# Last two experts of a layer: other PSUM banks for the last expert, scatter between its down halves, dense opening with two units

## What was changed

- `hidden_turned` of the last expert writes bank `G` instead of `Y`, waits for the last `silu_done` instead of the previous `y_low_done`, and stands between the two halves of the previous expert's down product. Its copy goes to a new buffer `hT_last`.
- The last down product goes to bank `U`. `add` of the expert before stands between its two halves. On ScalarE and VectorE the steps behind the last expert are written out in that order, with two units (`AHEAD`) split between the two outputs.
- `dense_cols` and `dense_turned` open with two units in place of three; `dense_rows` keeps three. VectorE makes the third unit's low part between the low parts of the two halves of the input (`input_low`), also behind the last expert stage, and ScalarE makes three units ahead of the opening in place of four.

```diff
+AHEAD = 2
-LATE = 2
+LATE = 3
...
-        unused_1 = sb("unused_1", [P, 512])
+        hT_last, unused_1 = sb("hT_last", [P, 2, P]), sb("unused_1", [P, 256])
...
-                        for j in range(HEAD):
+                        for j in range(AHEAD):
...
                 def hidden_turned(e):
 
                     pe.wait_ge(hid_ready[m], e + 1)
-                    if e:
+                    if e == NE - 1:
+                        pe.wait_ge(silu_done[m], e + 1)
+                    elif e:
                         pe.wait_ge(y_low_done[m], e)
...
-                        i = pe.transpose(Y[:, P * r:P * r + P], hid[:, P * r:P * r + P], ident[:])
+                        i = pe.transpose((G if e == NE - 1 else Y)[:, P * r:P * r + P], hid[:, P * r:P * r + P], ident[:])
...
-                def down(e):
+                def down(e, j):
 
                     pe.wait_ge(hid_copied[m], e + 1)
...
+                    turned, y = (hT_last, U) if e == NE - 1 else (hT, Y)
+                    w = tile(m, down_at(e) + j)
+                    for r in range(2):
+                        for h in range(2):
+                            i = pe.matmul(y[OWN * h:OWN * h + OWN, :], turned[:, r, OWN * j:OWN * j + OWN], w[:, D * r + 512 * h:D * r + 512 * h + 512],
+                                          start=(j + r == 0), stop=(j + r == 2))
+                    i.then_inc(tiles_used, 1)
...
+                    gate_up(e, 1)
+                    slots_turned(e)
+                    if e:
+                        down(e - 1, 0)
+                        if e == NE - 1:
+                            hidden_turned(e)
+                        down(e - 1, 1)
+                down(NE - 1, 0)
+                add(NE - 2)
+                down(NE - 1, 1)
+                add(NE - 1)
...
# ScalarE
+                output(NE - 2)
+                split(AHEAD)
+                output(NE - 1)
+                split(SPLIT - LATE - AHEAD)
...
# VectorE
-                    tiles_low(act_low, act_high, (f"{m + 1}.xT0", f"{m + 1}.xT1"))
+                    input_low(f"{m + 1}.xT")
...
-                split(SPLIT - HEAD)
+                split(SPLIT - AHEAD - 1)
+
+            def input_low(name):
+
+                for t in range(TT):
+                    if t:
+                        split(1)
+                    tiles_low(act_low, act_high, (f"{name}{t}",), t)
...
+                hidden_copied(NE - 1)
+                output(NE - 2)
+                split(AHEAD)
+                output(NE - 1)
```

More of the change, by code:

```diff
@@ L773, in dense_cols @@
                                 i.then_inc(unit_used, 1)
-                    n += HEAD
-                for j in range(HEAD if head is not None else 0, 4):
+                    n += AHEAD
+                for j in range(AHEAD if head is not None else 0, 4):
                     unit_ready(n)
@@ L1129, in add @@
                                 i.then_inc(sums_done[m], 1)
[L1131 to L1138, removed]
+                for e in range(NE):
+                    if e:
+                        pe.wait_ge(silu_done[m], e)
+                    if e % QUAD == 0:
+                        pe.wait_ge(x_packed[m], GROUPS * (e // QUAD + 1) if e else 1)
+                    gate_up(e, 0)
+                    if e:
                         hidden_turned(e - 1)
@@ L1147, in experts_own @@
                         gather(m, e // QUAD + 1, e % QUAD, PLACES)
[L1148 to L1154, removed]
+                    if e == 0:
+                        pe.wait_ge(x_packed[m], GROUPS)
+                    gate_up(e, 1)
+                    slots_turned(e)
+                    if e:
+                        down(e - 1, 0)
[6 more added lines that the diff above has]
+                add(NE - 1)
             def sums_started(m):
@@ L1554, in experts_own @@
             def experts_own(m):
-                G, Y, PLACES = (ps[:, b, :] for b in (0, 2, 3))
+                G, U, Y, PLACES = (ps[:, b, :] for b in range(4))
                 flat = lambda b: b.rearrange("p b n -> p (b n)")
@@ L1570, in output @@
                     act.wait_ge(gates_copied[m], e + 1)
-                    A(out_high[:], Y, ACT.Copy, scale=slot_gate[:, e % 2:e % 2 + 1]).then_inc(y_high_done[m], 1)
-                for e in range(NE + 2):
+                    A(out_high[:], U if e == NE - 1 else Y, ACT.Copy, scale=slot_gate[:, e % 2:e % 2 + 1]).then_inc(y_high_done[m], 1)
+                for e in range(NE):
                     if e >= 2:
                         output(e - 2)
[L1576 to L1582, removed]
+                    silu(e)
+                    if e < NE - QUAD:
+                        packed(m, e // QUAD + 1, e % QUAD, PLACES)
+                    places_turned(e)
+                output(NE - 2)
+                split(AHEAD)
+                output(NE - 1)
+                split(SPLIT - LATE - AHEAD)
                 if m == DEPTH:
@@ L2076, in experts @@
                     else:
-                        tiles_low(act_low, act_high, ("2.x2T0", "2.x2T1"))
+                        input_low("2.x2T")
                 ended = n, turned, roots, sums_of_squares, means, chain.n
@@ L2081, in experts @@
                     experts_all(m)
-                    split(HEAD)
+                    split(AHEAD)
                     if m < DEPTH:
@@ L2103, in finished @@
                     mix_scaled(1)
-                    tiles_low(act_low, act_high, ("2.xT0", "2.xT1"))
-                split(SPLIT - HEAD)
+                    input_low("2.xT")
+                split(SPLIT - AHEAD - 1)
[4 more added lines that the diff above has]
+                    tiles_low(act_low, act_high, (f"{name}{t}",), t)
             def experts_all(m):
@@ L2122, in experts_own @@
             def experts_own(m):
-                U, Y = ps[:, 1, :], ps[:, 2, :]
+                G, U, Y = (ps[:, b, :] for b in range(3))
                 by_run = lambda v: v.rearrange("q (p r) -> q p r", r=2)
@@ L2132, in hidden_copied @@
                     dve.wait_ge(hid_turned[m], e + 1)
-                    V.tensor_copy(hT[:].rearrange("p r s -> p (r s)"), Y[:, 0:2 * P]).then_inc(hid_copied[m], 1)
+                    dst, src = (hT_last, G) if e == NE - 1 else (hT, Y)
+                    V.tensor_copy(dst[:].rearrange("p r s -> p (r s)"), src[:, 0:2 * P]).then_inc(hid_copied[m], 1)
                 def output(e):
                     dve.wait_ge(y_high_done[m], e + 1)
-                    V.scalar_tensor_tensor(out_low[:], Y, slot_gate[:, e % 2:e % 2 + 1], out_high[:].bitcast(F32), ALU.mult, ALU.subtract).then_inc(y_low_done[m], 1)
+                    V.scalar_tensor_tensor(out_low[:], U if e == NE - 1 else Y, slot_gate[:, e % 2:e % 2 + 1], out_high[:].bitcast(F32), ALU.mult, ALU.subtract).then_inc(y_low_done[m], 1)
                 def slot_gates(e):
@@ L2156, in experts_own @@
                         choose(e // QUAD + 1).then_inc(picks_made[m], 1)
-                    if 0 < e <= NE:
+                    if e:
                         hidden_copied(e - 1)
[L2159 to L2163, removed]
+                    product(e)
+                    slot_gates(e)
+                hidden_copied(NE - 1)
+                output(NE - 2)
+                split(AHEAD)
+                output(NE - 1)
             for l in range(DEPTH):
@@ L2454, in _ @@
             experts(DEPTH)
-            split(SPLIT - HEAD + 10)
+            split(SPLIT - AHEAD - 1 + 10)
             dve.wait_ge(S["moe_added"], TT)
```

## The computation

```python
for e in range(N_EXPERTS):                       # grouped_moe, hier_moe
    h = jax.nn.silu(xt @ w_gate[e]) * (xt @ w_up[e])
    y = y + gate[:, e:e + 1] * (h @ w_down[e])
x = layer_norm(DN_ALPHA * x + h, ln_g[l, 2], ln_b[l, 2])
...
q, k, v, r, a_low, u, v_sgu = split_proj(x @ w_in[l])    # the next dense product
```

## Baseline

| | |
|---|---|
| time, median of 3 runs | 1472.97 us (1471.21 to 1473.91) |
| the profiled execution's own time | 1467.86 us |
| its span in the profile | 1466.1 us |
| mean granted TensorE clock | 0.982 |
| TensorE busy (PE) | 1402.8 us, 96% of the span |
| VectorE (DVE), ScalarE (ACT) busy | 601.6 us, 496.8 us |
| DMA | 422.64 MB, mean 288 GB/s |
| chain that ended last | PE 90%, DVE 5%, ACT 3%, issue 1% |

### One profiled run, no edit

The page is one execution under the profiler, slowest core; times in us unless marked ns, Lnnn a source line. Parts: engine busy times, 40 slices in busy tenths (PEclk is TensorE's granted clock), DMA queues, the critical chain, the costliest instruction groups (busy, mean ns, idle before and its releaser), DMA issues.

```text
span 1466.1 us, 20955 instructions
## 1 busy us (share of the span) xinstructions
PE 1402.8 (96%) x8943; PEld 1006.1 (69%) x8943; DVE 601.6 (41%) x998; ACT 496.8 (34%) x692; POOL 55.7 (4%) x95
## 2 busy tenths in 40 slices
PE   7999999999998999999999999899999999999996
PEld 5788976555555788987655554788787775555545
DVE  4677434111114585645111112657666651111124
ACT  5454434111113644443211111466464431111123
POOL 5000000000001000000000000100000000000000
PEclk9999999999999999998999999999999999999999
DMA  9546458999999545648899999553443669999980
GB/s 324 203 156 212 150 205 342 423 421 421 421 420 345 183 150 182 214 167 309 325 421 421 421 420 412 190 173 116 138 149 110 266 256 399 420 421 421 421 357 30
DMA packets 90804, 422.64 MB, mean 288 GB/s; under 512 B 7069, under 2 KB 7233, under 8 KB 53841
## 3 DMA queue, kind: packets, MB, share of 16 engines
q1 hardware_dynamic: 86528, 407.92, 71.6%
q0 software_dynamic: 4176, 13.30, 2.7%
HBM read 420.15 MB, written 1.05 MB: 287 GB/s over the span
## 4 chain that ended last, share of the span: by engine, by line
PE 90%; DVE 5%; ACT 3%; issue 1%; POOL 0%; DMA 0%; DVEq 0%; POOLq 0%; ACTq 0%
PE ps L1078 23%; PE ps L1114 12%; PE ps L750 5%; PE ps L751 5%; PE ps L755 5%; PE ps L1126 4%; PE ps L800 4%; PE ps L866 4%; PE ps L801 3%; PE ps L805 3%; PE ps L873 3%; PE ps L867 3%; PE ps L995 3%; PE ps L1103 2%; PE ps L913 1%
## 5 line engine op out<-in xcount | busy, mean ns | idle before, releaser
L1822 DVE TENSOR_TENSOR raw_low<-raw,w_high 128x1024 fp32r<-128x1024 f32 x198 | 237.1, 1223 | 168.7 <-ACT w_high L1464 168.0
L1464 ACT ACTIVATE w_high<-raw 128x1024 fp32r<-128x1024 f32 x198 | 206.4, 1057 | 259.8 <-PE ps L755 117.2
L2129 DVE TENSOR_TENSOR hid<-silu_g,ps 128x256 f32<-128x256 f32 x48 | 29.4, 612 | 253.9 <-PE ps L1078 253.9
L750 PE MATMUL ps<-w_high,act_high 128*128 128x512 f32 x272 | 112.1, 412 | 8.4 <-DVE raw_low L1822 3.6
L751 PE MATMUL ps<-raw_low,act_high 128*128 128x512 f32 x272 | 109.7, 403 | 0.0
L2137 DVE SCALAR_TENSOR_TENSOR out_low<-ps,stats,out_high 128x512 fp32r<-128x512 f32 x48 | 36.0, 751 | 171.2 <-ACT out_high L1571 171.2
L755 PE MATMUL ps<-w_high,act_low 128*128 128x512 f32 x272 | 104.3, 397 | 0.0
L1078 PE MATMUL ps<-raw,own_odd 128*64 128x256 f32 x800 | 91.6, 380 | 0.0
L866 PE MATMUL ps<-act_high,w_high 128*128 128x256 f32 x288 | 81.7, 287 | 5.4 <-issue 3.4
L1566 ACT ACTIVATE spread<-ps 128x288 fp32r<-128x288 f32 x48 | 19.7, 411 | 186.7 <-PE ps L1103 186.7
L1571 ACT ACTIVATE out_high<-ps,stats 128x512 fp32r<-128x512 f32 x48 | 33.0, 687 | 146.4 <-PE ps L1114 146.4
(11 more groups left out here) (414 smaller groups left out, 2562.8 us busy)
## 6 DMA issues: line engine op xcount, KB each, us to landing
raw<-in_w_up SPq DMA_DIRECT2D x46, 1024.0 KB, 10.9
raw<-in_w_in SPq DMA_DIRECT2D x44, 1024.0 KB, 9.1
raw<-in_w_gate SPq DMA_DIRECT2D x44, 1024.0 KB, 12.9
raw<-in_w_down SPq DMA_DIRECT2D x41, 1024.0 KB, 17.0
work<-in_w_down SPq DMA_DIRECT2D x23, 1024.0 KB, 19.9
work<-in_w_gate SPq DMA_DIRECT2D x21, 1024.0 KB, 7.7
w_lent<-in_w_gate SPq DMA_DIRECT2D x18, 1024.0 KB, 12.9
w_lent<-in_w_down SPq DMA_DIRECT2D x14, 1024.0 KB, 15.2
```

The lines of the kernel that those rows point to most:

```text
L750: pe.matmul(bank[:, t, :], xh, wh, start=(k == 0), stop=False)
L1464: A(split_unit(n)[0], raw_unit(n), ACT.Copy).then_inc(high_ready, 1)
L1822: V.tensor_tensor(split_unit(n)[1], raw_unit(n), split_unit(n)[0].bitcast(F32), ALU.subtract).then_inc(low_ready, 1)
```

## Expected

The prediction took TensorE to bound the kernel where the change acts, except at the seams. Its terms, 5.0 + 1.4 - 1.2 = 5.2 us less, gave 1467.8 us, between 1465.0 and 1471.2 us.

## Timing with the edit

New time over old: 0.9977, so close to no change.

| | before | with the change |
|---|---|---|
| time, median of 22 runs | 1471.36 us (1464.73 to 1474.15) | 1466.99 us (1462.94 to 1473.90) |
| ratio of times | | 0.9977, 95% interval 0.9966 to 0.9988 |
| span of the profiled execution | 1466.1 us | 1461.7 us |
| TensorE busy in it | 1402.8 us | 1402.4 us |
| span less TensorE's busy time | 63.3 us | 59.3 us |

The kernel is faster by 0.23%, 3.4 us by the ratio (1.8 to 5.0 us) and 4.4 us between the two profiled executions. TensorE's busy time is the same within 0.4 us and its mean clock is equal, so in sum these two executions differ in TensorE's idle time, 4.0 us less. That holds for the sum only: their stretches of lower clock lie at different places and happen to cancel.

The account below looks back on a forecast made before the run.

Parts of the forecast that it names:

- The read-out wait at the stage ends: End of three expert stages: TensorE's wait for the last-but-one down product's read-out goes, 1.7 us each, minus 5.0 us.
- The start of the program: Program start: units come free about 2.4 us earlier, so most of the 1.7 us for nar_low goes, minus 1.4 us.
- The wait behind the last stage: Behind the last expert stage: third unit's 1.22 us low part stands between the input's two low parts, plus 1.2 us.
- The way to the other side: Stage ends: weight tiles not landed, ScalarE's units delay last output; 2.5 us in each, 1476 us; slower 0.04.

Follow-up runs that it names:

- the one with the fillers: The change plus nine filler matmuls of 256 columns on TensorE inside the wait for the input's last low part; ratio to the kernel before 0.9969.

## Looking back

### Why the prediction was right, and where a term was off

**The read-out wait at the stage ends: right, and it is the main cause.** The prediction said that TensorE's 5.0 us of waiting for the read-out of the last down product but one (1.7 us in each of three stages) would vanish, since 1.8 us of the last down product stand in its place. The wait is gone from the trace, and from the last slot product to the last scatter each stage end takes 10.22 us where it took 11.78, 4.7 us in all. With the stage ends changed alone, the dense openings as before and all three units of the opening split ahead of the last output, the kernel took 0.9980 of the time before (0.9962 to 0.9999), 3.7 us less at an equal granted clock, as much as the whole change. With the third unit's low part behind the last output it was only 1.7 us less at an equal clock and 1.0001 by the ratio; in its trace that part lengthens the waits behind the norms of two stages by 1.3 us in all. With the openings changed alone the kernel was slower, 1.0021 (1.0007 to 1.0034), 1.0 us at an equal clock.

**Banks or order.** The banks alone don't do it. With the other banks but the scatter ahead of both down halves the stage end takes 11.41 us and the time is that of before (0.9999). The order without the other banks was not run; by the kernel's waits it could not go ahead, since in one bank the last product would have to wait for the same read-out. The free bank lets the turning and the down product go ahead; the down half is the work that then stands in front of the scatter. The Trainium skill, "PSUM — Partial Sum Buffer", in its summary of rules for kernel authors, advises a different bank where PSUM is read while a matmul runs. The trace shows the use of it: the 1.89 us of down product run in one bank while 0.69 and 0.75 us of read-out run on the other.

**The start of the program: the right mechanism, half the size.** The prediction had the first weight units free 2.4 us sooner and 1.4 us of the wait for `nar_low` gone. The units came free 2.3 us sooner (19.76 in place of 22.05), but the third conversion then waited 1.83 us for its weights to land, until 23.60, and the wait fell only from 1.7 to 1.0 us, 0.7 us less in place of 1.4. The step that failed is the silent one that the weights would be there; the landing of the weights (until 23.60) set the time in place of the free unit (19.76). In the other traces with two units in the opening the wait is 0.8 to 1.5 us, and 2.1 us in the one with the fillers.

**The wait behind the last stage: right.** 1.2 us more was forecast, since a weight unit's low part of 1.22 us moved between the two low parts of the input; TensorE waits 3.97 us in place of 2.83, 1.14 us more. With that part made early again, in a kernel otherwise like the change, the wait was 2.83 us.

**The way to the other side: did not happen.** The prediction named 1476 us, for the case that weights had not landed at the stage ends and cost 2.5 us in each of three in place of the gain. No row stands behind the 2.5 us, and the sum does not come out: 1472.97 us with 7.5 us in place of the 5.0 us gained, and the other two terms (-1.4 and +1.2 us), is 1480.3 us. The weights of the last down product were there: TensorE has no wait on DMA at the stage ends. ScalarE waited 0.34 us for the opening's first weights in the second stage, and had 1.67 us to spare before the last output.

**The sum.** By rows it is -4.7, -0.7 and +1.1 us, -4.3 in all, and the profiled spans differ by -4.4. The forecast was -5.2 us, the times give -3.4 (-5.0 to -1.8), so the forecast change is too large. The forecast time, 1467.8 us, lies 0.8 us above the measured median, and two errors of opposite sign stand in that: it started from 1472.97 us, a median of three executions and 1.6 us above the median of 22, and its change is 0.8 us larger than the 4.4 us between the medians. From the median of 22 it would have been 1466.2 us. Of the excess, 0.7 us is the start and 0.3 us the difference between the 5.0 us of waits and the 4.7 us of shorter stage ends. The rest, 4.4 against 3.4 us, is within the interval; what makes it up stays open. Clock is a candidate, not a finding: mean granted clocks were 0.9785 over the executions of the change and 0.9797 and 0.9791 over two sets of the kernel before. Over 150 executions of all kernels a span grew by 1.0 us for each 0.001 of lower clock, so that is 0.6 to 1.2 us, but clocks scatter by 0.002 to 0.003 from one execution to the next.

**Does the longer last wait cost clock as well?** That is not shown. In the profile of the change the last product, behind the wait of 3.97 us, begins at the lower level of the clock (1.2 of 2.4 GHz); windows of TensorE's busy time, granted clock (PEclk) and DMA share, the columns being busy time and count for PE, PEld, DVE, ACT and POOL, of the kernel with the change:

```profile
1428.00:1434.00 6.00, 5.56 (x14) 4.39 (x15) 5.86 (x6) 2.36 (x4) 0.00 (x0) 0.53 0.00 0
```

and of the kernel before:

```profile
1435.00:1441.00 6.00, 5.65 (x25) 4.72 (x26) 6.00 (x7) 3.47 (x4) 0.00 (x0) 1.00 0.00 0
```

Its first twelve matmuls take 5.2 us from 1428.44, where those of before take 2.8 us from 1435.35: 2.4 us at this one place. But three kernels whose wait is 2.8 us as before also began that product at half clock (they have matmuls of 0.63 us there). The first ten matmuls took 3.7 to 4.0 us in them, 3.9 and 4.0 us in the other two with the wait of 4.0 us (the scatter ahead of both halves, the openings alone), 4.4 us with the change and 2.4 us before. Nor do mean clocks over all executions go with the wait: 0.9778 and 0.9782 in two kernels with the short one, 0.9773 and 0.9794 in two with the long one. So the longer wait is not needed for it; the kernel before, whose wait is as short, may lose this too in other executions than the profiled one. Whether the longer wait makes it more frequent is open. The Trainium skill, "TensorE: Matmul & The Clock Gate", Part 1, says that TensorE's clock has two levels that follow its recent activity, and that the same kernel shows different numbers of slow matmuls from run to run. The traces agree with the two levels (matmuls of this product start 0.43 or 0.23 us apart). Each kernel has one trace, so the second is borne out only by the mean clocks, 0.972 to 0.982 over the executions of the change.

### What to carry to other kernels

Where a small operand is turned through the bank that a product still occupies, look for banks whose readers are already done at the tail of a loop, and place half of the next product in front of whatever needs the read-out: 1.56 us a stage here, and 0.4 us with the bank but not the order. When VectorE's or ScalarE's preparations are moved to make room for it, follow them to their new place, since a part of 1.22 us in front of the norm of two stages gave back 1.3 us of 4.7. A unit that comes free sooner is worth no more than the time until its weights land.

### What the runs showed of the hardware

The times of one kernel follow TensorE's mean granted clock. The change alone had spans from 1461.2 us at a mean clock of 0.982 to 1472.2 us at 0.972. Its five executions at 0.982 lie from 1461.2 to 1464.6 us, and six at 0.975 or below from 1468.9 to 1472.2 us. An effect of 4 us is thus smaller than the spread of 11 us, and medians of the unchanged kernel over 3, 22, 35 and 23 executions lay at 1472.97, 1471.36, 1470.10 and 1470.38 us. Comparing spans at equal clock brought the scatter down to 1.4 us. Two profiles with the same mean clock (0.982 here) can still have their slow stretches in different places: a stretch of the third block's start ran at half clock before (matmuls 0.43 us apart from 1035.50) and at full clock after (0.23 us apart from 1033.76), and the last product the other way round.

A lower clock does not everywhere cost time. At the opening of the second expert stage the matmuls that pick an expert's tokens took 0.63 us each at half clock before and 0.40 us at full clock in the kernel with the stage ends changed alone and three units ahead of the last output. From the first of them to the first product it was 5.50 and 5.59 us all the same, with 1.5 us of idle time in the second; what TensorE waited for there is not settled.
